# The first weight tile contraction-outer in its own PSUM banks, and the gate products in four column groups

## The edit

The first tile now runs over k outside and the three regions inside, and accumulates in banks 1 to 3 of the PSUM tensor `X` in place of `G`. The x columns come in two DRAM arrays (384 and 656 columns) laid out without gaps, in nine parts along k, and the high and low parts are made two operations per k instead of three. The gate products no longer use the fp32r parts: they are plain fp32 on raw x with gain-scaled weights, cut to 32 weight columns, and five token blocks go to four column groups of the array (output partitions 0, 32, 64 and 96). Three transposes turn the gates instead of nine. VectorE waits for the gate products of a k (`gate_read`) before it overwrites raw x with the low part. `w_all` and `x_tok` are stored so that each DMA reads one block. Some of ScalarE's and GpSimd's work is put in another order: the weight's high part ahead of the squares, GpSimd's low part of the second half of `HEAVY[3]` ahead of the scaling, and root and gate steps inside the halves of tiles 2 and 3 (counted from 0).

```diff
-WARM_UP, STAY_WARM = 16, 4
-X_PARTS = (8, 4, 4)
+WARM_UP = (12, 6, 8)
+X_PARTS = [range(0, 1), range(1, 2)] + [range(k, k + 2) for k in range(2, KT, 2)]
+GATE_COLS = 256 + DT
+SPLIT_AT = (0, REGIONS[1][0], NT)
+GATE_BLOCKS = [(0, 0, 256), (1, 256, 384), (2, 512, 768), (3, 768, NT), (1, 384, 512)]
...
-                for r in range(3):
-                    for k in range(KT):
-                        if (r, k) == (0, 4):
-                            for _ in range(STAY_WARM):
-                                mm(X[:, 0, 0:128], ident[:, :], ident[:, :], start=True, stop=True)
-                        pe.wait_ge(x_low, KT * r + k + 1)
-                        gate_products(r, k)
-                        kh = k // 8
...
-                        last = three_products(G[:, r, 0:sizes[r]], kh, r, k)
+                warm(WARM_UP[0])
+                pe.wait_ge(gx_done, 2)
+                gate_products(0)
+                warm(WARM_UP[1])
+                gate_products(1)
+                warm(WARM_UP[2])
+                pe.wait_ge(lo_early, 1)
+                for k in range(KT):
+                    kh = k // 8
+                    if k % 2 and k + 1 < KT:
+                        gate_products(k + 1)
+                        gate_products(k + 2)
+                    if k in (4, 8):
+                        pe.wait_ge(*low_ready(HEAVY[0], kh))
+                    for r in range(3):
+                        if r < 2:
+                            pe.wait_ge(x_low, 2 * k + r + 1)
+                        last = three_products(X[:, 1 + r, 0:sizes[r]], kh, r, k)
+                        if k == KT - 1:
+                            last.then_inc(bank_full, 1)
...
-            def gate_products(r, k):
-                for n, part in enumerate((xhi, xlo)):
-                    last = mm(GX[r], gx[:, k], part[r][:, k], start=(k == 0 and n == 0), stop=(k == KT - 1 and n == 1))
+            def gate_products(k):
+                pe.wait_ge(x_in[PART_OF[k]], 32)
+                for n, (j, t0, t1) in enumerate(GATE_BLOCKS):
+                    r, at = int(t0 >= SPLIT_AT[1]), t0 - 256 * j
+                    last = mm(GX[32 * j:32 * j + 32, at:at + t1 - t0], gx[:, k], split[r][1][:, k, t0 - SPLIT_AT[r]:t1 - SPLIT_AT[r]],
+                              start=(k == 0 and n < 4), stop=(k == KT - 1), skip_group_check=True)
+                last.then_inc(gate_read, 1)
...
             low_w(HEAVY[3], 0)
             scale(HEAVY[0])
+            low_w(HEAVY[3], 1)
             scale(HEAVY[1])
...
+                if after and n:
+                    high_w(after, 0)
                 if n == 1:
-                    squares(range(8, 13))
+                    squares(range(8, 9))
                     fn(dec[:, 0:1], eps[:, 0:1], ACT.Sqrt)
-                if after:
-                    high_w(after, 0)
...
-                    evac_heavy(tile, (lambda: squares(range(13, 14)), lambda: squares(range(14, 15)), lambda: squares(range(15, 16))))
+                    evac_heavy(tile, (lambda: None, lambda: squares(range(9, 11)), lambda: squares(range(11, 13))))
```

More of the change, by code:

```diff
@@ L104 @@
 TOK_PARTS = 2 * (CHUNKS + 1)
-WARM_UP, STAY_WARM = 16, 4
-X_PARTS = (8, 4, 4)
+WARM_UP = (12, 6, 8)
+X_PARTS = [range(0, 1), range(1, 2)] + [range(k, k + 2) for k in range(2, KT, 2)]
+PART_OF = [n for n, ks in enumerate(X_PARTS) for _ in ks]
+GATE_COLS = 256 + DT
+SPLIT_AT = (0, REGIONS[1][0], NT)
+GATE_BLOCKS = [(0, 0, 256), (1, 256, 384), (2, 512, 768), (3, 768, NT), (1, 384, 512)]
 OUT_ROWS = tuple(range(4, 16)) + tuple(range(0, 4))
@@ L207, in encoder_program, with by_region @@
             AREA.append(AREA[-1] + 2 * KT * n * 4)
-        xhi = [lay(AREA[r], f"xhi{r}", [128, KT, n], R) for r, n in enumerate(sizes)]
-        xraw = [lay(AREA[r] + KT * n * 4, f"xraw{r}", [128, KT, n]) for r, n in enumerate(sizes)]
-        xlo = [lay(AREA[r] + KT * n * 4, f"xlo{r}", [128, KT, n], R) for r, n in enumerate(sizes)]
+        split = []
+        for here, n in ((AREA[0], SPLIT_AT[1]), (AREA[1], NT - SPLIT_AT[1])):
+            there, tag = here + KT * n * 4, len(split)
+            split.append((lay(here, f"xhi{tag}", [128, KT, n], R), lay(there, f"xraw{tag}", [128, KT, n]), lay(there, f"xlo{tag}", [128, KT, n], R)))
+        def by_region(part):
+            return [split[0][part]] + [split[1][part][:, :, a - SPLIT_AT[1]:b - SPLIT_AT[1]] for a, b in REGIONS[1:]]
+        xhi, xlo = by_region(0), by_region(2)
         ML, END = AREA[3], AREA[3] + 11616
@@ L245, in encoder_program @@
         su_ev = (gates("su_ev0", [128, LC, NC]), su_ev1, su_ev2)
-        gsb = gates("gsb", [128, CHUNKS + 1, 16])
+        gsb = gates("gsb", [128, CHUNKS + 1, 8])
         gtok = gates("gtok", [128, 2, ROWS])
@@ L389, in encoder_program @@
         xo_in = sem("xo_in")
-        x_in = [[sem(f"x_in{r}{n}") for n in range(X_PARTS[r])] for r in range(3)]
+        x_in = [sem(f"x_in{n}") for n in range(len(X_PARTS))]
+        gate_read = sem("gate_read")
         g_in_done, gw_in, gx_done = sem("g_in_done"), sem("gw_in"), sem("gx_done")
@@ L483, in load_w, with load_x @@
                 tile, kh = half
-                sp.dma_start(raw(half), w_all[AT[tile], :, 8 * kh:8 * kh + 8, :]).then_inc(wraw[SLOT[q]], 16)
-            def load_x(r, parts):
-                size = KT // X_PARTS[r]
+                sp.dma_start(raw(half), w_all[AT[tile], kh]).then_inc(wraw[SLOT[q]], 16)
+            def load_x(parts):
                 for n in parts:
-                    here = slice(size * n, size * n + size)
-                    sp.dma_start(xraw[r][:, here], x_past[r][:, here, :]).then_inc(x_in[r][n], 16)
+                    ks = X_PARTS[n]
+                    for r in range(2):
+                        sp.dma_start(split[r][1][:, ks.start:ks.stop], x_past[r][ks.start // 2, :, ks.start % 2:ks.start % 2 + len(ks)]).then_inc(x_in[n], 16)
             def load_tokens(n):
@@ L497, in load_tokens @@
                     sp.wait_ge(sq_done, n - TOK + 1)
-                sp.dma_start(tok_slots[n % TOK][0:rows], x_tok[128 * c:128 * c + rows, D // 2 * half:D // 2 * half + D // 2]).then_inc(tok_in[n % TOK], 16)
+                sp.dma_start(tok_slots[n % TOK][0:rows], x_tok[n, 0:rows]).then_inc(tok_in[n % TOK], 16)
             def load_toeplitz(f):
@@ L512, in _ @@
             sp.dma_start(gw[:, :, :], w_gate).then_inc(gw_in, 16)
-            load_x(0, (0,))
+            load_x((0,))
             for half in HALVES:
@@ L680, in _ @@
                     low_w(after, 0)
-                low_w(after, 1)
+                if tile != HEAVY[2]:
+                    low_w(after, 1)
                 if tile[0] == "ak" and tile[1] > 0:
@@ L729, in three_products, with heavy_half @@
                 return mm(o, wlo[:, kh, k % 8], xhi[r][:, k], start=False, stop=(k == KT - 1))
-            def heavy_half(tile, kh):
+            def heavy_half(tile, kh, after=()):
                 pe.wait_ge(*low_ready(tile, kh))
@@ L735, in heavy_half @@
                     s = FIRST_SEGMENT[tile] + j
-                    if kh == 0:
+                    if kh == 0 and tile != HEAVY[1]:
                         pe.wait_ge(*bank_free(s))
@@ L741, in heavy_half @@
                         last.then_inc(bank_full, 1)
+                    if j < len(after):
+                        after[j]()
                 if kh == 0:
@@ L745, in first_heavy, with warm @@
             def first_heavy():
+                def warm(n):
+                    for _ in range(n):
+                        mm(X[:, 0, 0:128], ident[:, :], ident[:, :], start=True, stop=True)
+                warm(WARM_UP[0])
                 pe.wait_ge(gx_done, 2)
-                for r in range(3):
-                    for k in range(KT):
-                        if (r, k) == (0, 4):
-                            for _ in range(STAY_WARM):
-                                mm(X[:, 0, 0:128], ident[:, :], ident[:, :], start=True, stop=True)
-                        pe.wait_ge(x_low, KT * r + k + 1)
-                        gate_products(r, k)
-                        kh = k // 8
[L757 to L760, removed]
-                        last = three_products(G[:, r, 0:sizes[r]], kh, r, k)
-                        if (r, k) == (2, 7):
-                            last.then_inc(heavy_first, 1)
-                    last.then_inc(bank_full, 1)
+                gate_products(0)
[16 more added lines that the diff above has]
+                            last.then_inc(bank_full, 1)
+                    if k == 7:
+                        last.then_inc(heavy_first, 1)
             def spread_roots():
@@ L771, in spread_roots @@
                 last.then_inc(rb_mm, 1)
-            def gate_products(r, k):
-                for n, part in enumerate((xhi, xlo)):
-                    last = mm(GX[r], gx[:, k], part[r][:, k], start=(k == 0 and n == 0), stop=(k == KT - 1 and n == 1))
-                if k == KT - 1:
-                    last.then_inc(gate_mm, 1)
+            def gate_products(k):
```

(98 more changed lines are left out.)

44 lines of the change are left out of this document (21 added, 23 removed).

## What the kernel has to compute

```python
h = _rmsnorm(x, g)                                  # x: 1024 prompt rows, 8 streams of 16 rows, D = 2048
(aq, ak, av, az, mq, mk, mv, mo, mz, mif, cb, cc, cx, cz, su, sz) = _split(h @ w_in)
gates = mif + b_if                                  # mif: 8 columns, mLSTM input and forget gates
ya = band attention(aq, ak, av)
ym = sigmoid(mo) * _mlstm(mq, mk, mv, gates[:4], log_sigmoid(gates[4:]))
yc = short convolution(cb, cc, cx)
ys = _s5(su, ...)
y = concatenate([silu(z) * yb for yb, z in ((ya, az), (ym, mz), (yc, cz), (ys, sz))])
x = rmsnorm(x + y @ w_out)                          # plus the new states and caches
```

## Where the time went without the edit

| | |
|---|---|
| median of 3 runs | 719.22 us (717.3 to 736.59) |
| the profiled execution's own time | 717.36 us |
| its span on the slowest core | 715.4 us |
| PE busy | 699.7 us (98%) |
| DVE, ACT, POOL busy | 358.6, 195.1, 166.7 us |
| HBM read, written | 118.95 MB, 15.66 MB |

### One profiled run, no edit

The page is one execution under the profiler, slowest core; times in us unless marked ns, Lnnn a source line. Parts: engine busy times, 40 slices in busy tenths (PEclk is TensorE's granted clock), DMA queues, the critical chain, the costliest instruction groups (busy, mean ns, idle before and its releaser), DMA issues.

```text
span 715.4 us, 12525 instructions; the slowest of 8 cores (712.1 to 715.4 us)
## 1 busy us (share of the span) xinstructions
PE 699.7 (98%) x5267; PEld 676.6 (95%) x5267; DVE 358.6 (50%) x844; ACT 195.1 (27%) x351; POOL 166.7 (23%) x154
## 2 busy tenths in 40 slices
PE   7999899999999999999999999999999999999995
PEld 6889899999999999999998899999999999999995
DVE  4730393018598899998043254346137334333312
ACT  5776632114211211101002311122122112543223
POOL 1000462222213413222010231363162424000011
PEclk9999999999999999999999999999999999999999
DMA  8999622434525255474079944776775597998461
GB/s 232 310 301 291 197 94 86 148 91 119 129 91 189 60 190 116 165 204 132 22 207 284 278 144 162 200 199 180 250 211 168 183 270 209 316 323 310 125 206 66
DMA packets 49531, 133.38 MB, mean 186 GB/s; under 512 B 9220, under 2 KB 18052, under 8 KB 48932
## 3 DMA queue, kind: packets, MB, share of 16 engines
q1 hardware_dynamic: 37108, 112.63, 53.5%
q10 hardware_dynamic: 12368, 19.96, 8.2%
HBM read 118.95 MB, written 15.66 MB: 188 GB/s over the span
## 4 chain that ended last, share of the span: by engine, by line
PE 85%; DMA 7%; SPq 4%; ACT 1%; POOL 1%; issue 1%; DVE 0%; DVEq 0%; ACTq 0%
PE G L710 20%; PE G L727 16%; PE G L729 16%; PE G L728 16%; PE G L1102 8%; DMA u_first<-x_tok 3%; DMA wr<-w_all 2%; SPq L498 2%; DMA xt<-x_tok 2%; SPq L490 1%; PE X L912 1%; PE X L822 1%; PE G L1117 1%; PE X L974 1%; SPq L484 1%; POOL wparts L628 1%
## 5 line engine op out<-in xcount | busy, mean ns | idle before, releaser
L727 PE MATMUL G<-xhi,wparts 128*128 128x400 f32 (+2 forms) x832 | 267.5, 321 | 2.6 <-POOL wparts L628 2.6
L729 PE MATMUL G<-xhi,wparts 128*128 128x400 f32 (+2 forms) x832 | 264.8, 318 | 0.0
L728 PE MATMUL G<-xlo,wparts 128*128 128x400 f32 (+2 forms) x832 | 264.7, 318 | 0.0
L727 PEld LDWEIGHTS G<-xhi,wparts 128*128 128x128 f32 x832 | 156.6, 188 | 8.3 <-POOL wparts L628 3.2
L728 PEld LDWEIGHTS G<-xlo,wparts 128*128 128x128 f32 x832 | 156.5, 188 | 0.0
L729 PEld LDWEIGHTS G<-xhi,wparts 128*128 128x128 f32 x832 | 156.4, 188 | 0.0
L710 PE MATMUL G<-xs,wr 128*128 128x144 f32 (+1 forms) x976 | 123.4, 285 | 1.2 <-DMA wr<-w_all 1.2
L710 PEld LDWEIGHTS G<-xs,wr 128*128 128x128 f32 x976 | 121.5, 189 | 1.5 <-DMA wr<-w_all 1.4
L628 POOL TENSOR_TENSOR wparts<-wr,wparts 128x1024 fp32r<-128x1024 f32 x29 | 70.7, 2437 | 218.7 <-ACT wparts L1192 218.7
L1192 ACT ACTIVATE wparts<-wr 128x1024 fp32r<-128x1024 f32 x32 | 33.8, 1055 | 91.7 <-PE G L729 85.6
L1941 DVE STREAM_TRANSPOSE VT<-Vt 32x256 f32<-32x256 f32 x64 | 27.9, 436 | 44.5 <-DMA Vt<-s_inputs 43.6
(11 more groups left out here) (401 smaller groups left out, 802.2 us busy)
## 6 DMA issues: line engine op xcount, KB each, us to landing
wr<-w_all SPq DMA_DIRECT2D x107, 512.0 KB, 7.8
w_mid<-w_all SPq DMA_DIRECT2D x28, 512.0 KB, 6.3
w_late<-w_all SPq DMA_DIRECT2D x16, 512.0 KB, 10.9
xt<-x_tok SPq DMA_DIRECT2D x9, 512.0 KB, 11.4
xraw<-x SPq DMA_DIRECT2D x4, 800.0 KB, 21.3
xraw<-x SPq DMA_DIRECT2D x8, 384.0 KB, 9.7
xs<-x_tok SPq DMA_DIRECT2D x5, 512.0 KB, 12.4
abias<-bias_p ACTq DMA_DIRECT2D x4, 640.0 KB, 11.5
```

What stands on the lines that cost most here:

```text
L727: mm(o, whi[:, kh, k % 8], xhi[r][:, k], start=(k == 0), stop=False)
L728: mm(o, whi[:, kh, k % 8], xlo[r][:, k], start=False, stop=False)
L729: return mm(o, wlo[:, kh, k % 8], xhi[r][:, k], start=False, stop=(k == KT - 1))
```

## A guess before measuring

TensorE, busy 98% of the span, was taken as the bound, so time saved there should reach the end. 6.5 + 1.8, some 8 us off about 718.5, gave a forecast of 711 us, range 706 to 717.

## Timing with the edit

Change in run time: +1.8%.

The changed kernel took 731.05 us (median of 5 runs, 730.91 to 731.59) where the kernel before, five runs in the same comparison, had 717.3 and 719.22 us and three times 736.59 to 738.13. The ratio is 1.018 (95% interval 1.0146 to 1.0214); it sets the changed kernel against before's two runs near 718 us, because the three others are counted as disturbed, while the changed kernel had no run without a lowered clock on most of its cores. The predicted range, 706 to 717 us, does not hold it.

What follows compares the result with a forecast made beforehand.

Steps and rivals of the forecast that it cites:

- The first tile ends 6 to 7 us earlier, at 41 to 43 us: First tile, until then 8.15 to 48.88 us: supply and TensorE's own sum meet at 41 to 43 us.
- 33 us of work: New first tile: TensorE's total work, gates and main products, put at 33 us.
- 23.0: First tile: the main products' share of the 38.4 us stream before the change, 23.0 us.
- The four column groups overlap, 0.63 us per k: First tile's fp32 gates: neighbouring column groups overlap, 0.63 us per k, 10.2 us in all against 15.4, 5 us saved.
- The rival, fp32 blocks that run one after another for 29 us: First tile's gate blocks don't overlap between large products, cost 29 us or more; time near 725 us; no chance of its own.
- x lands near 36 us, and the supply and TensorE's sum meet: First tile's loads: 9.6 MB, last x near 36 us, about 5 us more for the engines, meeting at 41 to 43 us.
- The wait of 1.8 us goes: At 74.46 us TensorE had waited 1.81 us for a low part; the new order takes that away.
- the 8 that were summed: Whole kernel: 6.5 us from the first tile plus 1.8 us from the wait, some 8 us off about 718.5.

Runs made afterwards that it cites:

- the pause of 3.3 us: Changed kernel with TensorE made to wait at about 350 us, ahead of the plain fp32 stretch, until GpSimd scaled the last heavy tile with past; ratio to before 0.9974.
- a wait that cost nothing: Changed kernel with one added TensorE wait on GpSimd's scaling that caused no pause, in two versions (meant for 368 and about 150 us); 709.2 and 709.46 us.

## Afterwards

### Why the prediction was wrong

**The main cause of the measured 731.05 us is TensorE's clock, not the changed work.** In the profiled run the granted clock fell to 0.81 on all eight cores at 374 us and stayed there until 534 us. Run again as it was in a later session, the same kernel kept 0.996 to 0.997 and took 709.1 us, where the kernel before took 716.86 us beside it: ratio 0.989 (0.9875 to 0.9904). Both traces of the changed kernel are level at 371 us (the same matmul starts at 371.17 and at 371.18), and 21.9 us apart at the first matmul from `w_late` (617.9 against 596.0), which is the whole difference of the spans. In that stretch, 32 records of plain fp32 took 4.90 us instead of 4.08.

Inside the first comparison the same shows: where a pair of cores kept 0.996 or 0.997, it took 705.6 to 707.0 us, as in the repeat, beside others at 727.9 to 729.5 in the same execution. And the 1.018 sets a full clock against a lowered one: beside before's three longer times, 736.59 to 738.13 us (their clocks are not on record), the changed kernel was the shorter by 5.7 us, 731.05 against a median of 736.74.

The Trainium skill, "TensorE: Matmul & The Clock Gate", section "Seeing it yourself", tells of a peak-current limiter that takes a die to 13/16 of the clock when three or more of its cores run dense matmuls. By that rule the level agrees, 13/16 being 0.8125 beside the 0.81 of the rows, and once two cores of the kernel before were at 0.811 and 0.813 over a whole execution of 822.59 us; but eight cores ran at 0.996 to 0.997 for whole executions in the repeat, 98% busy, so here dense matmuls on all cores did not suffice. And in the profiled run the clock was back at 1.00 from 534 us while TensorE stayed 100% busy.

**"The first tile ends 6 to 7 us earlier, at 41 to 43 us" was mis-sized.** The tile ended at 44.3 us (44.1 in the repeat) instead of 48.88: 4.5 to 4.7 us. The loop over k began late. Its first main product ran at 12.12 us, while warm-up records and the gates of the first two k filled the time from 7.59; the prediction had counted 33 us of work from about 8 us on, as before, where the first main product ran at 8.69. The gates of two k take 1.2 us of that; the rest, some 3 us, is the late start. Part of it is the warm-up itself: VectorE had the weight's first low part ready at 10.42 us and x's at 9.82, but sixteen warm-up records, issued ahead of the wait for them, ran from 10.32 to 12.12. Besides, the main products took 24.5 us and not 23.0: around each of the seven later gate blocks the full-array matmul ahead and the one behind start their follower about 0.1 us late each, which used up what the gates saved over the estimate.

**"The four column groups overlap, 0.63 us per k" held, with room.** 0.53 us per k was measured, 8.6 us in all against an expected 10.2 and 15.4 before. The rival, fp32 blocks that run one after another for 29 us, is out; its time of 725 us also took off the saving on the gates that it denies, and by its own terms (8 + 23 + 29 us, 11 us later than before, and the wait of 1.8 us gone) it stood near 728. The Trainium skill, same page, section "Part 3: Packing small matmuls — row/col tiling", says that small matmuls at different tile positions run concurrently in the array; by that rule the rows agree: 20 records of 208 columns on average in 1.06 us, 0.053 us each, where one of 128 columns on the full array took about 0.13 us.

**"x lands near 36 us, and the supply and TensorE's sum meet" was nearly so.** The page shows 249 and 325 GB/s in the first two slices of 18.2 us, 10.5 MB by 36.4 us, and TensorE waited 0.3 us for x in the first tile on the slowest core and at most 0.7 on any: its own sum set the end, not the supply.

**"The wait of 1.8 us goes" was right, and mis-sized as a gain on its own.** In the kernel before it stood on four of eight cores (0.5 to 2.0 us). With the old order put back into the changed kernel the ratio to before was 0.9925 (0.9911 to 0.994), and TensorE waited 2.37 us in its profiled run; so the order is worth 0.35% on top of the new first tile, 2.5 us. Put into the kernel before alone it gave 0.13% (0.9987), 0.9 us. The new first tile without it gave 0.75%, 5.4 us. Together 7.8 us were measured between the medians, near the 8 that were summed, but that is in part luck, as the terms are others. By the traces of before and of the repeat, 4.7 us come from the first tile, 1.8 from the wait and about 0.6 from the second tile (23.15 us from start to start after, 23.8 before without the wait; that this is the three transposes in place of nine is not shown). That is 7.0 us at the first matmul from `w_mid`. Two later waits of before, 2.0 us, are gone in the repeat too, and the prediction had no term for them:

```profile
390.11 4.19 PE L710 MATMUL G<-xs,wr 128*128 128x144 f32 x32 [1.25 <-DMA wr<-w_all]
406.13 0.39 PE L727 MATMUL G<-xhi,wparts 128*128 128x256 f32 x1 [0.79 <-POOL wparts L628]
```

With them it is 9.3 us at the first matmul from `w_late` (605.3 against 596.0), and 8.5 at the end of the spans.

**The step that failed is one that the prediction never wrote down**: that a kernel which is 98% TensorE runs at the clock of the one profile that was read, 0.996 to 0.998. It named a slow rival only in the work (serial gate blocks), and its range held no room for a drop of the clock, although one of before's three times, 736.59 us, stood 17 us above the others. What the runs showed in its place is a clock of 0.81 for 160 us, worth 21.9 us, nearly three times the gain of 7.8. In the first comparison before had 736.59 to 738.13 us in three of five runs, and the changed kernel 730.91 to 731.59 us in all five.

**What stays open.** Why the clock fell there in every run of the changed kernel and not in every run of before. Either that is chance and the session, or the change makes the drop more likely where it is near: the cores are closer in step (0.5 us apart at the same matmul instead of 2.5) and TensorE pauses less (371.3 us busy of the first 374, before 368.1). Neither is enough, as the repeat had both and kept its clock. Nor is the drop bound to one session: in two later ones, on two chips, pairs of cores showed 0.950 to 0.956 again, in two of six executions with the second tile's old order put back and in four of nine with the pause of 3.3 us, but in none of twelve of the changed kernel as it is or with a wait that cost nothing, and in none of 31 of the kernel before. With the order alone put into the kernel before, one of eleven had a pair at 0.943 and 0.944. In five more executions, two of them of the kernel before, the four cores of one die went to 0.811 to 0.925. So an execution with a lowered clock is no sign of one edit, and whether the change makes it more frequent is not shown either way. A kernel with the cores set apart was not run.

### What to carry to other kernels

Where TensorE is busy nearly all the time on all eight cores, put the clock into the sum as a term: one outlying time among three is a reason to give a second mode a chance of its own, priced here at 22 us for 160 us at 0.81 on a core that is kept busy. Compare the granted clocks before any row of work, look for the last instruction at which the two traces are still level, and run the unchanged kernel again in another session before explaining a loss by the edit. Look at every core before a wait of the slowest is priced: the 1.8 us stood on half of the cores only, and gave 0.9 us alone. And a pause of TensorE of 3.3 us cost between 2.9 and 5.9 us here, as the clock behind it held or fell.

### What the runs showed of the hardware that was not expected

- At a granted clock of 0.81 not all matmuls slow by the same factor. Plain fp32 records of 144 columns went from 4.08 to 4.90 us per 32, a factor of 1.20; fp32r matmuls of 400 columns, in the rows that follow (the first and the sixteenth of a row of them in the changed kernel at 0.81, the first and the thirteenth in the repeat at 1.00), start 0.205 us apart instead of 0.182, a factor of 1.13. By these factors 160 us at 0.81 lose 18 to 27 us, an estimate, and 21.9 were lost; the clock alone would give 30.

```profile
442.44 0.38 PE L742 MATMUL G<-xhi,wparts 128*128 128x400 f32 x1
...
445.52 0.37 PE L742 MATMUL G<-xhi,wparts 128*128 128x400 f32 x1
```

```profile
432.76 0.34 PE L742 MATMUL G<-xhi,wparts 128*128 128x400 f32 x1
...
434.94 0.35 PE L742 MATMUL G<-xhi,wparts 128*128 128x400 f32 x1
```

- The drop takes all cores, pairs of cores or one die: with the second tile's old order put back, cores 2 and 3 showed 0.954 and 0.955 and took 728.7 and 729.1 us in one execution while cores 0 and 1 beside them had 0.995 and 0.997 and took 709.5 and 708.2; in another, cores 0 to 3 were at 0.818 to 0.823 and took 809.3 to 811.3 us.
- The same pause of 3.3 us on eight cores was answered in three ways: two cores were at 0.50 for about 6 us behind it although they were kept busy, five for about half as long by their mean clock of 0.86, and one kept 1.00. Their spans grew by 5.9, 4.6 to 5.6 and 2.9 us. Waits of 1.81 us in the kernel before and of 2.37 us with the old order put back left the clock at 1.00.
- Gate blocks on 32-column tiles and full-array matmuls do not change over for nothing: behind the last full-array matmul of 400 columns the first gate record starts after 0.26 to 0.28 us instead of 0.18, and the first full-array matmul behind the gates holds the next back by about as much. Seven blocks cost some 1.4 us, an estimate from these rows.
